# A second layer norm formed by rows on VectorE and turned by transposes

### What does this kernel compute?

```python
def layer_norm(x, g, b):
    mu = x.mean(-1, keepdims=True)
    var = jnp.square(x - mu).mean(-1, keepdims=True)
    return (x - mu) * lax.rsqrt(var + LN_EPS) * g + b

mix = hybrid_token_mixer(h, positions, w_in[i], w_out[i], attn_sinks[i])
h = layer_norm(ALPHA * h + mix, ln1_g[i], ln1_b[i])
h = layer_norm(ALPHA * h + conv_ffn(h, ...), ln2_g[i], ln2_b[i])     # the second norm
gate = jax.nn.sigmoid(h @ w_ple_gate[i])                             # 1024 x 1024
h = h + gate * (p[i] @ w_ple_proj[i])
```

### Which lines change?

`h2` = `centred` times the reciprocal root plus the bias row is formed on VectorE in two halves, each directly behind the centring of its half, and no longer as one operation behind the remainders. Four plain transposes a half turn it into the same PSUM banks. The bias rows' products with the identity, the products with the scaled identity, and ScalarE's forming of the scaled identity go.

```diff
@@ semaphores and buffers @@
-        diag = sb("diag", [P])
-        n_var, n_rstd, n_diag, n_cg, n_T, n_hi, n_lo = (
-            sem("n_" + n) for n in ("var", "rstd", "diag", "cg", "T", "hi", "lo"))
+        n_var, n_rstd, n_cg, n_h, n_T, n_hi, n_lo = (
+            sem("n_" + n) for n in ("var", "rstd", "cg", "h", "T", "hi", "lo"))
@@ TensorE @@
             pe.wait_ge(c_done, NF)
-            pe.wait_ge(gains_s, 16)
-            tiles = [(half, k, slice(half * W + k * P, half * W + (k + 1) * P)) for half in range(2) for k in range(4)]
-            for half, k, cols in tiles:
-                mm(bank(T_BANK[half])[:, k * P:(k + 1) * P], gains[:, 1, cols], ident, start=k == 0, stop=False,
-                   skip_group_check=True)
-            pe.wait_ge(n_diag, 1)
-            for half, k, cols in tiles:
-                if k == 0:
-                    pe.wait_ge(n_cg, half + 1)
-                last = mm(bank(T_BANK[half])[:, k * P:(k + 1) * P], centred[:, cols], diag[:, :], start=False,
-                          stop=k == 3, skip_group_check=True)
-                if k == 3:
-                    last.then_inc(n_T, 1)
+            for half in range(2):
+                pe.wait_ge(n_h, half + 1)
+                for k in range(4):
+                    last = transpose(bank(T_BANK[half])[:, k * P:(k + 1) * P],
+                                     h2[:, half * W + k * P:half * W + (k + 1) * P])
+                last.then_inc(n_T, 1)
@@ ScalarE @@
-            act.wait_ge(n_rstd, 1)
-            A(diag[:, :], ident, ACT.Identity, scale=rstd2[:, :]).then_inc(n_diag, 1)
             for half in range(2):
                 act.wait_ge(n_T, half + 1)
@@ VectorE @@
                 V.scalar_tensor_tensor(out=centred[:, cols], in0=bank(D_BANK[half]), scalar=mean[:, 0:1],
                                        in1=gains[:, 0, cols], op0=ALU.subtract, op1=ALU.mult).then_inc(n_cg, 1)
+                dve.wait_ge(n_cg, half + 1)
+                dve.wait_ge(n_rstd, 1)
+                V.scalar_tensor_tensor(out=h2[:, cols], in0=centred[:, cols], scalar=rstd2[:, :],
+                                       in1=gains[:, 1, cols], op0=ALU.mult, op1=ALU.add).then_inc(n_h, 1)
 
             for half in range(2):
                 dve.wait_ge(n_hi, half + 1)
                 tiles = slice(4 * half, 4 * half + 4)
                 split_lo(h2T_lo[:, tiles, :].rearrange("p k t -> p (k t)"), bank(T_BANK[half]),
                          h2T_hi[:, tiles, :].rearrange("p k t -> p (k t)")).then_inc(n_lo, 1)
-
-            dve.wait_ge(n_rstd, 1)
-            dve.wait_ge(n_cg, 2)
-            own(V.scalar_tensor_tensor(out=h2[:, :], in0=centred[:, :], scalar=rstd2[:, :], in1=gains[:, 1, :],
-                                       op0=ALU.mult, op1=ALU.add))
-            settle()
```

### What does the profiler show before the change?

One profiled execution on the slowest core, in us unless ns is written; L12 is line 12 of the kernel. 1 busy time (PEld: TensorE's weight loads), 2 busy tenths in 40 slices (PEclk: granted clock), 3 DMA queues, 4 the chain that ended last, 5 costly groups with the idle time before them and its releaser, 6 DMA issues.

```text
span 264.2 us, 5418 instructions; the slowest of 8 cores (262.7 to 264.2 us)
## 1 busy us (share of the span) xinstructions
PE 252.1 (95%) x1884; PEld 235.1 (89%) x1884; DVE 168.0 (64%) x354; ACT 102.9 (39%) x201; POOL 5.4 (2%) x16
## 2 busy tenths in 40 slices
PE   7699998998999999999999999999999999999894
PEld 7499997777999999999699999999999999997783
DVE  0389366889765470644548567778777758977623
ACT  1015102589412221140483454564564536551221
POOL 4000020000000000000000000000000000000000
PEclk9999999997999999999999999999999999999999
DMA  6999999970025904999999878999999999700002
GB/s 146 287 348 351 336 367 340 342 238 1 0 94 205 315 27 145 309 315 321 346 330 316 305 244 278 348 320 300 344 337 360 331 362 353 254 2 2 0 0 83
DMA packets 12123, 64.11 MB, mean 243 GB/s; under 512 B 1760, under 2 KB 3264, under 8 KB 4928
## 3 DMA queue, kind: packets, MB, share of 16 engines
q1 hardware_dynamic: 10512, 61.69, 69.3%
q10 hardware_dynamic: 1584, 2.07, 2.7%
HBM read 62.73 MB, written 0.52 MB: 239 GB/s over the span
## 4 chain that ended last, share of the span: by engine, by line
PE 74%; DMA 12%; SPq 6%; DVE 4%; issue 3%; ACT 1%; DVEq 0%; ACTq 0%
PE bank L673 30%; DMA slot<-x_units 12%; PE bank L588 6%; PE bank L354 5%; PE bank L355 4%; PE bank L356 4%; PE bank L682 4%; PE bank L694 4%; PE bank L683 4%; SPq L315 3%; PE bank L740 1%; PE bank L745 1%; PE bank L741 1%; PE bank L575 1%; PE bank L655 1%
## 5 line engine op out<-in xcount | busy, mean ns | idle before, releaser
L673 PEld LDWEIGHTS bank<-hT,slot 128*128 128x128 f32 x704 | 82.2, 190 | 2.6 <-issue 0.7
L673 PE MATMUL bank<-hT,slot 128*128 128x130 f32 x704 | 82.8, 275 | 0.0
L1236 DVE SCALAR_TENSOR_TENSOR conv_ab<-bank,conv,conv_ab 128x128 f32<-128x128 f32 x88 | 30.7, 349 | 21.8 <-ACT conv_ab L900 16.9
L945 DVE TENSOR_TENSOR down_lo<-slot,down_hi 128x1024 fp32r<-128x1024 f32 x22 | 26.7, 1215 | 0.0
L900 ACT ACTIVATE conv_ab<-bank,conv 128x128 f32<-128x128 f32 x44 | 20.0, 453 | 14.7 <-PE bank L673 14.5
L754 ACT ACTIVATE down_hi<-slot 128x1024 fp32r<-128x1024 f32 x22 | 23.0, 1047 | 4.5 <-DMA slot<-w_units 4.5
L945 DVE TENSOR_TENSOR part<-slot,part 128x512 fp32r<-128x512 f32 (+1 forms) x20 | 20.0, 1004 | 0.2 <-issue 0.2
L682 PE MATMUL bank<-down_hi,g_hi 128*128 128x512 f32 x44 | 19.2, 436 | 0.1
L912 ACT ACTIVATE conv_ab<-conv_ab 128x128 f32<-128x128 f32 x22 | 6.8, 310 | 31.5 <-DVE conv_ab L1236 31.5
L754 ACT ACTIVATE part<-slot 128x512 fp32r<-128x512 f32 (+1 forms) x20 | 17.4, 874 | 2.8 <-issue 2.8
L361 PE MATMUL bank<-slot,slot 128*128 128x130 f32 x160 | 18.0, 275 | 0.0
(11 more groups left out here) (212 smaller groups left out, 390.9 us busy)
## 6 DMA issues: line engine op xcount, KB each, us to landing
slot<-w_units SPq DMA_DIRECT2D x49, 1024.0 KB, 11.9
slot<-x_units SPq DMA_DIRECT2D x6, 1024.0 KB, 30.0
slot<-lead SPq DMA_DIRECT2D x5, 256.0 KB, 10.1
gains<-ln SPq DMA_DIRECT2D x1, 1024.0 KB, 9.9
slot<-xw ACTq DMA_DIRECT2D x3, 256.0 KB, 7.4
slot<-lead ACTq DMA_DIRECT2D x2, 256.0 KB, 9.8
cst_b<-cst_b_in SPq DMA_DIRECT2D x1, 324.0 KB, 23.2
slot<-xw ACTq DMA_DIRECT2D x2, 128.0 KB, 3.4
```

The source lines that it names most:

```text
L673: last = mm(dst, w[:, part, k, :], hT[:, k, :], start=k == 0, stop=k == NK - 1)
L945: return V.tensor_tensor(dst, src, hi.bitcast(fp32), ALU.subtract)
L1236: last = V.scalar_tensor_tensor(out=c, in0=u, scalar=par[:, 2 - back:3 - back], in1=c, op0=ALU.mult, op1=ALU.add)
```

### How long did it take before?

| | before |
|---|---|
| median of 3 runs | 267.68 us (266.75 to 267.91) |
| the profiled execution's own time | 265.77 us |
| its span, slowest of 8 cores | 264.2 us (262.7 to 264.2) |
| PE busy | 252.1 us, 95% of the span |
| DVE busy | 168.0 us, 64% |
| ACT busy | 102.9 us, 39% |
| granted TensorE clock, mean of a core | 0.985 to 0.998 |

### What was predicted before the run?

The prediction took TensorE's gapless gate products to the end as the bound. A longer chain of 0.4 us plus a clock fall of 1.3 us gave 1.7 us over 267.68, to 269.4; it predicted 269.3 us, range 268.0 to 270.3.

### Did it help?

Slower: a run takes 0.7% more time than it did.

Timed against each other in 22 runs each, the kernel before takes 266.77 us and the changed one 268.81 us (medians). The ratio is 1.007, with a 95% interval of 1.0049 to 1.009, or some 1.9 us more. The forecast was 269.3 us from 267.68, a growth of 1.6 us, with a chance of 0.60 for slower and 0.37 for the same. The interval excludes no change, so the kernel is slower, by under one per cent. Runs in which a whole die was held at a lower clock are left out of the ratios but not of the medians, so a ratio here is not quite the quotient of the two medians beside it.

The account below looks back on a forecast made before the run.

Parts of the forecast that it names:

- The gate products run without a gap to the end: After the second norm: TensorE's gate products, starting at 248.77 us, run unbroken, so any delay of their start ends later.
- VectorE's two row halves: Second norm: two half rows of about 0.7 us each, now in the path, start the gate products 0.4 us later.
- The wide addition that VectorE loses: Second norm on VectorE: the removed addition lies off the path, so its loss gives nothing.
- The clock falls: Gate products: TensorE's idling before the transposes lowers the granted clock, costing an estimated 1.3 us; chance three in four.
- If the clock stays up: Gate products: clock stays up or recovers within the idle gap, leaving only 0.4 us, 268.1 us; same given 0.37.

### Why was the prediction right?

The main cause: TensorE stands idle for 3.15 us ahead of the transposes, because the bias products that filled that time are gone and the row halves on VectorE come later; on every core the granted clock then falls from 1.00 to 0.50, at the latest as the gate products start. The changed kernel takes 1.007 times the time of before (268.81 against 266.77 us). With products for nothing put into the waits, and VectorE's work and the transposes unchanged, the ratio is 1.001 (0.9977 to 1.0043) and the clock stays at 1.00 on all cores through the gate products.

- *The gate products run without a gap to the end, so a delay of their start ends the kernel later.* Right: on the slowest core their start lies 6.07 us behind the start of the norm's statistics where it lay at 5.41 before, and the first piece then takes 7.88 us in place of 5.91. Of these 2.6 us 0.3 come back behind the first piece, and the core's span is 2.3 us longer.
- *VectorE's two row halves, about 0.7 us each, and the second centring behind the reciprocal root, start the gate products 0.4 us later.* The order was right. VectorE's row halves take 0.75 us at 246.16 and at 247.74 (forecast 246.15 and 247.65), and TensorE follows at 247.06 and 248.64 (forecast 247.0 and 248.5). At full clock the chain costs 0.3 us: with TensorE kept at work the gate products start 5.69 to 5.72 us behind the start of the statistics, against 5.39 to 5.50 before. The forecast's 0.4 us was 0.1 too long.
- *The wide addition that VectorE loses gives nothing.* Up to the end of the first gate piece nothing was given back: with the clock held up that interval is 0.3 us longer than before, which is the chain's delay. Behind it the forecast missed something. In the three kernels that form the norm's result by row halves the last sigmoid stands 5.68 to 5.70 us behind the load of the sigmoid's table wherever the clock is at 1.00; in the kernel before, and in the one that lacks only the bias products, it is 5.95 to 5.98 us on every core. So 0.27 us come back, about as much as the chain costs. Those three kernels lack the wide addition and ScalarE's forming of the scaled identity; which of these gives it, or whether it is something else, is not shown.
- *The clock falls, with a chance of three in four, and costs 1.3 us.* It fell on all eight cores of the profiled execution. This term was the mis-sized one. It was put at up to 1.7 us for four microseconds of low clock and cut to 1.3 for the waits. On the slowest core the clock stayed at its lower level from 247 us to past 253, over both groups of transposes (1.09 us each, not 0.63) and most of the first gate piece: 1.97 us in that piece and about 0.36 us ahead of it (6.07 less 5.71), 2.3 us in all. On the core with the smallest loss it was 1.6 us. The ground for it was weaker than the forecast took it for. The dip in the attention that it was priced from is on one core of eight in the kernel before; five other cores show the same transposes with the same wait of 0.52 us and keep 1.00. That the fall came on every core here goes with the far longer wait of 3.15 us.
- *If the clock stays up, only the chain's delay is left.* Shown as it was put, 1.001 with the clock held up, but the two small terms, 0.3 us lost and 0.27 us given back, nearly cancel, and the interval cannot tell 0.4 us from nothing.

That the sum came out near is in part luck: the clock's term was 0.3 to 1.0 us too small, the chain's 0.1 too large, and the 0.27 us that come back were not in it. The whole kernel's ratio gives 1.9 us, where 1.6 had been forecast.

That the removed bias products were what held the clock is shown from the other side too. Taken alone from the kernel before, with the scaled identity and everything else left, the kernel takes 1.0049 times as long (1.0021 to 1.0077). Seven cores show the fall, and on these the time from the statistics to the end of the first gate piece is 12.56 to 13.92 us; the eighth kept its clock, and its time stayed at 11.31 us, that of before. Put back into the changed kernel as work for nothing they hold the clock on seven of eight cores, at a ratio of 1.0026 (1.0000 to 1.0052). Whether that is dearer than the longer filling (1.001) the intervals don't tell.

The Trainium skill, page "TensorE: Matmul & The Clock Gate", section "What's actually happening", says that a gate sets the array's clock by how busy TensorE has lately been, at half or at full rate. The traces agree for this fall: stretches within it read 0.50, those after it 1.00, and gate products follow each other every 0.43 or every 0.23 us. They are not the only levels that the traces show: on two cores of the changed kernel the clock reads 0.81 from 259 to 262 us, behind the first gate piece, and no run here shows why.

### What carries over to other kernels?

Work of TensorE that is on no chain can still be earning its place: before taking it away, look at how long the engine then stands idle, and at the granted clock of what follows. Here the saved bias products, 1.95 us of TensorE's time, cost 1.6 to 2.3 us in what runs behind them, so it was the dense stretch at the lower clock that set the price. Where the idle time can't be avoided, products into a bank that is overwritten anyway can hold the clock: fifteen of them held it on all eight cores here, at a price that the interval doesn't show (up to 1.0043), and eight of them on seven.

### What did the runs show that was not expected?

- The fall doesn't come to every core alike. With the bias products alone gone, one core of eight idled like the others and kept its clock (11.31 us against 12.56 to 13.92 for the interval), and with two waits of 1.36 and 0.96 us one core of eight lost it. Since the slowest core counts, a rare fall is still paid for.
- The attention's dip is such a rare fall. In each of the five profiled executions the slowest core is one that has it, though no run changes the attention: it is on one core in the kernel before, in the changed one and in the one with fifteen products for nothing, on three with eight such products, and on five with the bias products alone gone. A time of the slowest core thus holds a share that has nothing to do with the change.
- The low clock outlasts the idle time by far: TensorE was back at unbroken gate products from 249.4 us and the clock rose only past 253 us, so an idle time of 3.15 us cost about 2.3 us beyond the waiting.
- The low clock reaches the norm's own chain: four transposes took 1.09 us against 0.63, and the eight products with the scaled identity 3.75 us against 2.02.
